# Latent norms summed over four row groups, the attention bias mask moved from GpSimd to VectorE, and the up weights loaded ahead of the bias

## The diff under test

Each latent norm now sums the tokens in four quarters: quarter q goes through columns of ones into partitions 32q to 32q+31, so the sums of 640 tokens stand in 160 columns. Scaling, root and reciprocal work on 128x160; then one matmul per row group spreads its quarter back to all partitions in PSUM, and the latents are scaled with that as an operand. The two norms have squares, sums and roots with semaphore counts of their own. Only rotation 0 stands ahead of the norms on VectorE; the others, and the mask that GpSimd added, stand behind them. TensorE makes turns 2 to 4 after the first three up units, and a unit's first products wait chunk by chunk. The up weights are issued ahead of the bias load. `QW` is 160.

```diff
-        sq, rstd = g["x"][:, 0:5], g["x"][:, 5:7]
+        sq = g["x"][:, 0:5]
+        ms, root, rstd = (g["x"][:, i, 0:2 * QW].rearrange("p (n t) -> p n t", n=2) for i in (5, 6, 7))
...
+        QS, QP = SAMPLE // 4, PROMPT // 4
+
+        def spread(n):
+
+            return ps[:, 0:4, n * QW:n * QW + QS], ps[:, 0:4, n * QW + QS:(n + 1) * QW]
+
+        def quarters(a):
+            return a.rearrange("p (q t) -> p q t", q=4)
...
-            sp.dma_start(g["bias"][:], layer_row(io["bias"], layer)).then_inc(bias_loaded, 16)
             up.start(sp, wuq[:], layer_row(io["w_uq"], layer).rearrange("(k p) n -> p k n", p=P))
             up.start(sp, wukv[:], layer_row(io["w_ukv"], layer).rearrange("(k p) n -> p k n", p=P))
-            sp.wait_ge(normed.sem, 1 + 3 + 1 + 4)
+            sp.dma_start(g["bias"][:], layer_row(io["bias"], layer)).then_inc(bias_loaded, 16)
+            sp.wait_ge(normed.sem, 6 + 4)
...
-        @block.gpsimd
-        def _(pool):
-
-            pool.wait_ge(bias_loaded, 16)
-            flat = g["bias"][:].rearrange("p a b c -> p (a b) c")
-            pool.tensor_tensor(flat, flat, cst[:, C_WIN:C_WIN + GRID_W].unsqueeze(1).broadcast_to([P, HEADS * 16, GRID_W]),
-                               ALU.add).then_inc(bias_ready, 1)
-
         @block.scalar
         def _(act):
             for c in range(3):
-                act.activation(sq[:, c, :], cq[:, c, :], ACT.Square)
+                last = act.activation(sq[:, c, :], cq[:, c, :], ACT.Square)
+            last.then_inc(sq_ready, 1)
...
-            act.wait_ge(ms_ready, 2)
-            act.activation(rstd, rstd, ACT.Sqrt).then_inc(root_ready, 1)
+            for n in range(2):
+                act.wait_ge(ms_ready, n + 1)
+                act.activation(root[:, n], ms[:, n], ACT.Sqrt).then_inc(root_ready, 1)
             for i in range(NU):
                 act.wait_ge(up_done, i + 1)
                 for dst, a, z in units[i][0]:
-                    act.activation(dst, pair(2 * (i % 3), z), ACT.Copy).then_inc(up_copied, 1)
+                    act.activation(dst, pair(2 * ((i + 2) % 3), z), ACT.Copy).then_inc(up_copied, 1)
...
-            pe.wait_ge(sq_ready, 1)
-            for b, chunks in ((0, (0, 1, 2)), (2, (3, 4))):
-                for a, z, bank in ((0, SAMPLE, b), (SAMPLE, T, b + 1)):
+            for n, chunks in ((0, (0, 1, 2)), (1, (3, 4))):
+                pe.wait_ge(sq_ready, n + 1)
+                for first, width, at in ((0, QS, 0), (SAMPLE, QP, QS)):
                     for c in chunks:
-                        last = pe.matmul(ps[:, bank, 0:z - a], cst[:, C_ONE:C_ONE + P], sq[:, c, a:z],
-                                         start=(c == chunks[0]), stop=(c == chunks[-1]))
-            last.then_inc(sums_done, 1)
-            for r in range(2, len(rots) - 1):
-                turn_rotary(r)
+                        for q in range(4):
+                            last = pe.matmul(ps[32 * q:32 * q + 32, 4 + n, at:at + width], cst[:, C_ONE:C_ONE + 32],
+                                             sq[:, c, first + q * width:first + (q + 1) * width], start=(c == chunks[0]), stop=(c == chunks[-1]))
+                last.then_inc(sums_done, 1)
+            for n in range(2):
+                pe.wait_ge(rstd_ready, n + 1)
+                for q in range(4):
+                    last = pe.matmul(ps[:, q, n * QW:(n + 1) * QW], cst[32 * q:32 * q + 32, C_ONE:C_ONE + P], rstd[32 * q:32 * q + 32, n],
+                                     start=True, stop=True)
+                last.then_inc(spread_done, 1)
             pe.wait_ge(up.sem, 32)
-            pe.wait_ge(normed.sem, 1 + 3)
             for i, (dsts, nk, lhs, rhs, n) in enumerate(units):
-                b = 2 * (i % 3)
-                if i == 3:
-                    pe.wait_ge(normed.sem, 1 + 3 + 1 + 4)
+                b = 2 * ((i + 2) % 3)
+                if i == 1:
+                    pe.wait_ge(normed.sem, 6 + 4)
...
                     for k in range(nk):
+                        if i == 0 and a == 0:
+                            pe.wait_ge(normed.sem, 2 * (k + 1))
...
                 last.then_inc(up_done, 1)
+                if i < 3:
+                    turn_rotary(2 + i)
...
             rotate(0)
-            rotate(1)
-            v.wait_ge(sums_done, 1)
-            v.tensor_scalar(rstd[:, 0, :], pair(0), 1.0 / QR, EPS, ALU.mult, ALU.add).then_inc(ms_ready, 1)
-            v.tensor_scalar(rstd[:, 1, :], pair(2), 1.0 / KVR, EPS, ALU.mult, ALU.add).then_inc(ms_ready, 1)
-            rotate(2)
-            v.wait_ge(root_ready, 1)
-            normed.link(v, v.reciprocal(rstd[:, 0], rstd[:, 0]))
-            for c in range(3):
-                normed.mark(v.scalar_tensor_tensor(out=cq[:, c, :], in0=cq[:, c, :], scalar=vec[:, V_QG + c:V_QG + c + 1],
-                                                   in1=rstd[:, 0, :], op0=ALU.mult, op1=ALU.mult))
-            normed.link(v, v.reciprocal(rstd[:, 1], rstd[:, 1]))
-            for c in range(2):
-                for a, z, ka in SPLIT:
-                    dst = kt[:, K_CKV + c, ka:ka + z - a]
-                    normed.mark(v.scalar_tensor_tensor(out=dst, in0=dst, scalar=vec[:, V_KVG + c:V_KVG + c + 1],
-                                                       in1=rstd[:, 1, a:z], op0=ALU.mult, op1=ALU.mult))
-            for r in range(3, len(rots)):
+            for n, width in ((0, QR), (1, KVR)):
+                v.wait_ge(sums_done, n + 1)
+                v.tensor_scalar(ms[:, n], ps[:, 4 + n, 0:QW], 32.0 * 32.0 / width, 32.0 * 32.0 * EPS, ALU.mult, ALU.add).then_inc(ms_ready, 1)
+            for n in range(2):
+                v.wait_ge(root_ready, n + 1)
+                v.reciprocal(rstd[:, n], root[:, n]).then_inc(rstd_ready, 1)
+            v.wait_ge(spread_done, 2)
+            for n, first, chunks in ((0, V_QG, 3), (1, V_KVG, 2)):
+                for c in range(chunks):
+                    for (a, z, ka), r in zip(SPLIT, spread(n)):
+                        dst = cq[:, c, a:z] if n == 0 else kt[:, K_CKV + c, ka:ka + z - a]
+                        normed.mark(v.scalar_tensor_tensor(out=quarters(dst), in0=quarters(dst), scalar=vec[:, first + c:first + c + 1],
+                                                           in1=r, op0=ALU.mult, op1=ALU.mult))
+            for r in range(1, len(rots) - 1):
                 rotate(r)
+            v.wait_ge(bias_loaded, 16)
+            flat = g["bias"][:].rearrange("p a b c -> p (a b) c")
+            v.tensor_tensor(flat, flat, cst[:, C_WIN:C_WIN + GRID_W].unsqueeze(1).broadcast_to([P, HEADS * 16, GRID_W]),
+                            ALU.add).then_inc(bias_ready, 1)
+            rotate(len(rots) - 1)
```

More of the change, by code:

```diff
@@ L650, in latent_heads @@
         up = Load(sem("up_weights_loaded"))
-        sq_ready, sums_done, ms_ready, root_ready, out_done = (
-            sem(n) for n in ("lat_sq_ready", "lat_sums_done", "lat_ms_ready", "lat_root_ready", "prompt_out_done"))
+        sq_ready, sums_done, ms_ready, root_ready, rstd_ready, spread_done, out_done = (
+            sem(n) for n in ("lat_sq_ready", "lat_sums_done", "lat_ms_ready", "lat_root_ready", "lat_rstd_ready", "lat_spread_done",
+                             "prompt_out_done"))
+        QS, QP = SAMPLE // 4, PROMPT // 4
[3 more added lines that the diff above has]
+            return a.rearrange("p (q t) -> p q t", q=4)
         normed = Count(sem("lat_normed"))
```

## The program it belongs to

```python
q = (rmsnorm(mla_cq, lp['mla_q_norm']) @ lp['mla_w_uq'])     # rank 384 -> 4 heads x (64 + 32)
c_kv = rmsnorm(mla_ckv, lp['mla_kv_norm'])                    # rank 256
q_rope = axial_rope(q_rope); k_rope = axial_rope(mla_kr)      # sample tokens only
kv = ckv_all @ lp['mla_w_ukv']                                # 4 heads x (64 keys + 64 values)
dq, dk = axial_rope(df_q), axial_rope(df_k)                   # queries and keys of the differential branch
# rmsnorm(x, g) = x * rsqrt(mean(x * x) + EPS) * g
```

## Baseline

| | |
|---|---|
| time before, median of 3 runs | 3142.76 us (3139.83 to 3143.06) |
| profiled execution, its own time | 3139.35 us |
| its span | 3137.5 us |
| busy: TensorE matmul, VectorE, ScalarE, GpSimd | 88%, 64%, 46%, 13% of the span |
| first pass through the stage: first instruction, last copy out of PSUM | 241.22 us, starts at 290.08 us |
| second pass: bias load issued | 1784.1 us |

### Its profile

How to read it: one execution, slowest core, us unless ns; L and a number is a source line. 1 busy time by engine, 2 the same in 40 slices (tenths; PEclk the granted TensorE clock), 3 DMA queues, 4 the chain that set the end, 5 groups by cost and what they waited for, 6 DMA issues and landing times. The chain is left out here.

```text
span 3137.5 us, 45304 instructions
## 1 busy us (share of the span) xinstructions
PE 2756.5 (88%) x17828; PEld 2176.3 (69%) x17828; DVE 2013.8 (64%) x2649; ACT 1431.7 (46%) x1652; POOL 399.9 (13%) x150
## 2 busy tenths in 40 slices
PE   4997999797886999999769789996978689999994
PEld 4994878696774666666469767886968466666663
DVE  3216656756637998998542365566665478988994
ACT  2112544432213777777431134443322157777772
POOL 0001000010000233433000100000100003333410
PEclk7998999898997999999889989998989889999997
DMA  7212212135937999999532111221276679999992
GB/s 252 80 30 71 59 56 66 46 88 186 379 108 258 374 384 389 388 385 391 183 125 69 54 49 53 65 60 53 85 298 247 231 255 382 387 388 385 388 390 87
DMA packets 378680, 644.98 MB, mean 206 GB/s; under 512 B 13072, under 2 KB 124816, under 8 KB 377616
## 3 DMA queue, kind: packets, MB, share of 16 engines
q1 hardware_dynamic: 372368, 621.71, 54.6%
q0 software_dynamic: 6144, 20.98, 2.9%
HBM read 591.13 MB, written 51.51 MB: 205 GB/s over the span
## 5 line engine op out<-in xcount | busy, mean ns | idle before, releaser
L2116 DVE TENSOR_TENSOR w_lo<-expert_raw,w_hi 128x2048 fp32r<-128x2048 f32 x384 | 868.0, 2287 | 88.3 <-ACT w_hi L2066 87.9
L2066 ACT ACTIVATE w_hi<-expert_raw 128x2048 fp32r<-128x2048 f32 x384 | 736.7, 1920 | 334.8 <-PE ps L2022 275.8
L2020 PE MATMUL ps<-w_hi,xe_hi 128*80 128x512 f32 x1024 | 407.2, 398 | 11.3 <-DVE xe_lo L2121 11.3
L2021 PE MATMUL ps<-w_lo,xe_hi 128*80 128x512 f32 x1024 | 403.8, 394 | 0.0
L2022 PE MATMUL ps<-w_hi,xe_lo 128*80 128x512 f32 x1024 | 399.7, 390 | 0.0
L1988 POOL DMA_INDIRECT h<-tok_rows,rows x32 | 264.7, 8270 | 289.9 <-DMA sum_rows<-h,rows 182.3
L554 PE MATMUL ps<-h_hi,in_w_hi 128*128 128x320 f32 x640 | 200.2, 313 | 27.8 <-DVE h_lo L606 27.8
L2020 PEld LDWEIGHTS ps<-w_hi,xe_hi 128*80 128x80 f32 x1024 | 152.0, 148 | 92.1 <-DVE xe_lo L2121 11.7
L833 PE MATMUL ps<-h_hi,attention_gate_w_hi 128*128 128x320 f32 x640 | 207.2, 324 | 6.6 <-DVE attention_gate_w_lo L820 6.6
L1605 PE MATMUL ps<-branch_mix_hi,merge_w_hi 128*128 128x320 f32 x512 | 165.7, 324 | 53.4 <-DVE merge_w_lo L1684 47.2
L2022 PEld LDWEIGHTS ps<-w_hi,xe_lo 128*80 128x80 f32 x1024 | 152.1, 148 | 85.9 <-issue 0.9
(11 more groups left out here) (303 smaller groups left out, 5350.3 us busy)
## 6 DMA issues: line engine op xcount, KB each, us to landing
expert_raw<-in_exp_w_gate SPq DMA_DIRECT2D x64, 2048.0 KB, 10.8
expert_raw<-in_exp_w_up SPq DMA_DIRECT2D x64, 2048.0 KB, 10.2
expert_raw<-in_exp_w_down SPq DMA_DIRECT2D x64, 2048.0 KB, 11.0
mod_raw<-in_mod_w SPq DMA_DIRECT2D x20, 2048.0 KB, 11.8
in_raw<-in_w_mix SPq DMA_DIRECT2D x20, 1024.0 KB, 5.4
attention_gate_raw<-in_w_in SPq DMA_DIRECT2D x80, 256.0 KB, 3.3
gate_tanh_back<-gate_rows SPq DMA_DIRECT2D x64, 320.0 KB, 8.0
gate_rows<-cq SPq DMA_DIRECT2D x40, 320.0 KB, 2.3
```

The costliest lines, as they stand in the source:

```text
L2020: pe.matmul(ps[0:SLOTS, bank, :], hi[:, k, :], whi[:, s, w, :], start=(k == 0), stop=False)
L2021: pe.matmul(ps[0:SLOTS, bank, :], hi[:, k, :], wlo[:, s, w, :], start=False, stop=False)
L2066: act.activation(whi[:, (2 * i + kh) % SPLIT], raw[:, i % RAW, KH * kh:KH * kh + KH], ACT.Copy).then_inc(hi_ready, 1)
L2116: v.tensor_tensor(wlo[:, s], raw[:, i % RAW, KH * kh:KH * kh + KH], whi[:, s].bitcast(F32), ALU.subtract).then_inc(lo_ready, 1)
```

## Timing with the edit

The edit saved 1.0% of the run time.

The kernel takes 3108.1 us after the change (median of 4 runs, 3106.4 to 3112.0) against 3142.5 us before (4 runs), a ratio of 0.9896 with a 95% interval of 0.9884 to 0.9908. That is 34 us, or 29 to 36 us by the interval. The profiled span went from 3137.5 to 3106.0 us.

The account below looks back on a forecast made before the run. A serial chain was taken to bound the stage: VectorE's norms, then TensorE's up products. First product 16.5 us earlier, less 2.6 and 1.5, plus about 2: 15 to 16 us a layer; 3142.8 - 31 = 3112 us, range 3105 to 3121.

Parts of the forecast that it names:

- hold-up by GpSimd: Head of the stage: GpSimd's 8.82 us mask stretched the rotation's first product to 7.06 us; moving it gains about 6.4 us.
- the two reciprocals: Latent norms in the stage's head: each falls from 4.14 us at 128x640 to 1.15 at 128x160, 6.0 us less.
- The scaling of the latents: Ahead of the first up product: scaling in ten pieces instead of seven, from PSUM, counted as a cost without its own figure.
- the spread: Head of the stage, after the quartered norms: the spread and its wait cost 0.6 us.
- two rotations that leave the head of VectorE's chain: Rotations 1 and 2 leave the head of the stage, a gain of about 3.4 us.
- sums, mean and root: Latent norms in the stage's head: these shrink by about 4 us.
- about 2 us come back: TensorE's up products: idleness ahead falls to some 4 us; they had begun at a granted clock of 0.50 of full.
- waits for scaled chunks: Behind the first up product: such waits now lie between the products and cost about 1.5 us.
- the three turns: On TensorE behind the first up product: they now lie between the products and cost 2.6 us.
- The way to a slower kernel: Small, gapped matmuls keep TensorE at the lower clock through all products: 25 us a layer added, 3161 us; slower had chance 0.02.

## Afterwards

### Why the time fell, and what the prediction got right and wrong

**Main cause.** The stage that prepares the latent attention runs once in each of two layers, and its first up product (TensorE's multiplication by the up weights) now starts 8.6 us after the stage begins instead of 25.8. The stage went from 50.03 to 35.19 us in the first layer and from 50.11 to 36.20 in the second, 28.8 us of the 31.5 us between the two profiled spans. Two things did it: the mask no longer holds VectorE up, and the norms work on a quarter of the columns. First, with only the mask moved from GpSimd to VectorE the stage of the old kernel is 6.65 us shorter (6.13 in the second layer) and the kernel takes 3130.9 us against 3142.2. Second, with the norms put back to full width in the new kernel, all else as changed, its stage is 8.35 us longer (7.34) and it takes 3129.1 us against 3108.1. Start from the old kernel, move the mask (-6.65 us), add the new order of rotations, turns and loads (+0.16 us), then quarter the norms (-8.35 us), and the first layer's 14.84 us are accounted for. This split holds for this order of steps: the quartered norms without the new order were not run.

**The hold-up by GpSimd was read rightly.** The prediction took a 7.06 us VectorE product, ten times its neighbours, as blocked by GpSimd's mask, and put 6.4 us on it. With the mask moved alone it took 0.68 us and the stage was 6.65 us shorter. The profile shows no wait for this: the held time is counted as VectorE's busy time. Which operations are held was shown too. In each of the six passes with the mask on GpSimd (three kernels), one rotation product or add, with two SBUF operands, that started while the mask ran was held until 0.5 to 0.6 us after GpSimd ended. Scalings with one SBUF and one PSUM operand ran beside the mask in their usual 2.84 and 1.92 us. The Trainium skill, on the page "SBUF — State Buffer", section "Who interferes with whom", says that a VectorE instruction with two SBUF inputs contends with a GpSimd instruction that reads SBUF, that one with at most one SBUF input, outside the modes that use two ports, does not, and that the port pair they share is an exclusive lock, where the order of issue decides who blocks. The traces agree, with these numbers: in all six passes the mask had started before the operation that was held.

**The quartered norm: the operation's time was right, what it is worth on the path was not.** The prediction took 6.0 us off the head for the two reciprocals, by the duration of the same operation on 128x160 elsewhere in the trace. The two took 8.29 us before and take 2.15 us now, 6.1 us less of VectorE's time. But in the kernel before the first up product waited for one of them only. The second ran beside the up products, and the products that need it began 5.8 us after its scaling had ended:

```profile
266.76 4.15 DVE L765 RECIPROCAL x<-x 128x640 f32<-128x640 f32 x1
...
270.95 1.94 DVE L769 SCALAR_TENSOR_TENSOR kt<-kt,vec,x 128x512 f32<-128x512 f32 x4
...
278.68 5.33 PE L736 MATMUL ps<-kt,wukv 128*128 128x512 f32 x16
```

So the reciprocals gave 2.0 us ahead of the first product (4.18 us before, 2.15 for both now), not 6.0. The sums fell from 5.67 to 1.82 us (1.05 and 0.77), though they are 80 instructions instead of 20. The Trainium skill, on the page "TensorEngine Tiling (Array Packing)", section "Key Properties", says that independent tiles can work in parallel. The trace agrees in so far as the sums are 3.1 times shorter.

**Terms that were mis-sized.** Several steps missed, and they partly cancelled.
- The scaling of the latents was counted as a cost. The prediction's gains in the head add up to 19.8 us, less 0.6 for the spread, and it put the first product 16.5 us earlier; the remaining 2.7 us are what it charged for scaling in ten pieces from PSUM. Measured, that step gave 1.5 us: the first product waited 2.62 us for three scalings before and waits 1.15 us for the first chunk now. The 4.0 us too many for the reciprocals and the 4.2 us too few for the scaling cancelled by luck.
- It counted about 3.4 us for two rotations that leave the head of VectorE's chain, and about 4 us for sums, mean and root. Together they gave 8.0 us: the first reciprocal started 12.6 us after the stage start with the mask moved alone and starts at 4.6 us now. With the norms still wide it started at 9.9 us, and of these 2.7 us the rotations gave only about 0.5; the rest came from sums that start 1.4 us earlier and from the first mean, which ran beside them. In the kernel before, one rotation ran while VectorE would have waited for the sums (4.08 us of idle time still followed it), and the other one, once the mask no longer holds it, takes 1.9 us and runs beside ScalarE's root of 1.27 us. With the quartered norms VectorE is idle for only 0.83 and 0.68 us in the head, so by these rows the two rotations (3.8 us) would have cost some 2 us there; that is an estimate, and no run shows it.
- It said that about 2 us come back because TensorE would no longer begin its products at the lower clock, and set 1.5 us of waits for scaled chunks against that. Neither was there. The first unit's granted clock was 0.64 of full before and 0.66 after (5.31 and 5.02 us). Before, TensorE had made one turn in the nearly 15 us ahead of it; now it had made the short sums and the spread, and the clock was 1.00 when the unit began and fell to 0.50 within it. After the first unit began TensorE did not idle between the products. From the first up product to the next stage it is 26.64 us instead of 24.26; the 2.4 us are the three turns now between the units, 0.86 us each, less 0.3 us in the first unit. In the second layer the lower clock set in during the norm already, and the first unit took 5.85 us where it took 5.18 in the first layer; that is most of why that pass is 1.0 us longer.
- It put no price on the order of the loads. In the new kernel that order decides: with the bias load issued first again the first product starts 3.3 us later, after 4.5 us of idle time that the weights end, and the kernel takes 3115.5 us. In the old kernel the weights landed long before the first product.

**The sum.** The prediction had the first product 16.5 us earlier, 2.6 + 1.5 - 2 = 2.1 us given back behind it, and so should have said 14.4 us a layer; it said 15 to 16. Measured were 17.2 us earlier (6.4 from the hold-up, 8.0 from the rotations, sums, mean and root, 2.0 from the reciprocals and 1.5 from the scaling, less 0.7 for the wait for the spread), 2.4 us given back, 14.84 us in the first layer and 13.9 in the second. The total of 31 us thus came close to the 34 measured, in part because the misses in the head cancelled, and 3108.1 us lies in the stated range of 3105 to 3121, a little below the 3112 forecast. The way to a slower kernel that it named, TensorE held at the lower clock through all its products, did not come about: behind the first unit the granted clock was 1.00 until the stage ended.

**The parts do not add.** With the mask on GpSimd and the bias loaded first, and only the quartered norms and the new order left, the stage is 38.66 us, the same as with the mask on VectorE and the bias loaded first (38.79). There the held rotation delays nobody. With the weights loaded first and the mask on GpSimd, the same kernel pays 6.0 us in one layer and 0.75 us in the other; which of two VectorE operations meets the mask decides. A held operation costs what waits on it, from 0 to 6.7 us here for the same 8.8 us mask.

**What stays open.** The medians differ by 34 us, with an interval of 29 to 36 us, and the two passes explain 28.8. In the profiled spans the other 2.8 us lie outside the changed stage, where the instructions are the same. One profiled execution of each kernel does not settle them: in the seven profiled kernels of this study the time outside the two passes was between 3034.6 us (the kernel after) and 3039.2 us, and 3037.4 in the kernel before. So differences of a few microseconds between whole kernels, such as 10 us for the mask put back where the passes give 6.8, are not explained by the stage alone. No run was made on it, and no cause is claimed. The quartered norms with the old order of rotations and turns were not run either, so what that order is worth beside them is not shown.

### What to carry to other kernels

An instruction that takes many times what its neighbours of the same shape take, and ends with an instruction on another engine, can be a hold-up that the list of waits does not show; compare the durations of one line, not only its sum. Before counting a gain for work that is moved off a chain or made shorter, see whether it filled a wait there or ran beside something longer: of 6.1 us saved on two reciprocals, 2.0 lay on the path. When a chain is shortened, a load that used to land early can become the next thing to wait for, so its order has to be looked at together with the chain, as was done here.

### What the runs showed of the hardware

- A GpSimd add over 128x4096 took 8.82 us; VectorE did the same in 4.42 us.
- While GpSimd ran it, VectorE operations with two SBUF operands stood still until it ended, and those with at most one (scaling from SBUF and PSUM, and the mean from PSUM, 0.82 us) did not slow down.
- A hold-up on VectorE was followed by a lower clock on TensorE: a turn kept TensorE waiting for 3.56 us, and the unit behind it took 5.10 us at a mean grant of 0.67 instead of 3.41 at 1.00.
- The spread of the second norm, 8 matmul instructions, took 0.55 us at a granted clock of 1.00 in the first pass and 0.91 us at a mean of 0.53 in the second pass of the same kernel.
